# Squares beside the split of x, row scales inside the second product, tables and loads in another order, first state-space step six quarters later

## The chip, the cores and the metric

The kernel runs on all 8 cores of one Trainium2 chip. No core talks to another; each has its own slice of the prompt's queries and one sample. The metric is the device time of the slowest core in microseconds (us). Engines: PE (TensorE, products), DVE (VectorE), ACT (ScalarE), POOL (GpSimd), SP (SyncE, which issues all DMAs in one queue).

## What is computed

One layer of a hybrid decoder for 1024 prompt tokens and 8 samples of 4 tokens, with the same weights:

```python
h = rms_norm(x, norm_pre_mix); proj = h @ w_in        # -> xa | u | q | k | v | gates
ya = rglru_branch(xa, ...)    # conv of width 4, block gates, linear recurrence over time
yb = s5_branch(u, ...)        # complex diagonal state space, 32 groups x 64 states, GELU, GLU
yc = dilated_window_attention(q, k, v, k_past, v_past)
merged = sum(sigmoid(gate_i) * (branch_i @ w_proj_i))
x = x + rms_norm(merged @ w_out)
x = x + rms_norm(relu(rms_norm(x) @ mlp_w1) ** 2 @ mlp_w2)
```

## The kernel before, in words

Features lie on partitions, tokens (1028 = 1024 + 4) on columns. The first part is the *tape*: 22 tiles of `w_in`'s columns (4 of u, 6 of xa, 12 of k and v), each 128 rows wide, over all 1028 tokens. Each tile is 8 k-steps of three products in parts of float32 (`xg_hi`, `xg_lo` by `w_hi`, and `xg_hi` by `w_lo`), in PSUM banks 0 to 2 or 3 to 5 in turn. The weights come by DMA into `w_raw`, ACT writes `w_hi` (`weight_high`), POOL the rest `w_lo` (`weight_low`). x is split in the same way, by ACT (`xg_hi`) and DVE (`xg_lo`). The norm's factor is applied afterwards: squares of x (`x_square`, ACT) are summed into `x_sum` (POOL and DVE), a product with ones sums over partitions (`SQUARES`, PE), ACT takes the root (`x_roots`), DVE the reciprocal `rstd`, and POOL multiplies each tape row with it (`scale(n)`), after ACT has brought the row from PSUM to one of two `stage` slots (`tile_evac(n)`). SP stores the row, and `tile_evac(n)` waits for the store of row n-2, since it writes the same slot.

Between quarters of tiles, steps of the state space (S5) and of the recurrence (LRU) are set by a list, `PROG`. A tick is a quarter of a tile (n, part). `S5_TICK` is the tick of the first `states`; `turn`, `taps`, `states`, `out` of six groups follow in steps of 5 ticks, the recurrence (`gate_r`, `gate_i`, `root`, `scan` of six rows) begins 36 ticks after `S5_TICK` and takes 4 ticks a row. Every engine walks through the same list in its order, and a wait holds all that is behind it on its engine. The S5 tables come from a long chain of small DVE operations (`s5_angles`, powers, `turns`, `output_table`) and from POOL's `input_table`; SP lays u out for them (`u_ready`, `u_load`). `gate_set` gives the gates' PSUM banks: those of the tile that is not being computed. At `s5_end` SP issues, in this order, the S5 outputs, the recurrence's rows, the key cache and value cache (2.7 MB each), and a k and v row. Behind the tape come the core's own columns: q, gates, attention, projections and the MLP (`own` products).

Of the kernel before, what the change touches and what calls it, by code (L numbers as in the profile page):

```python
# [17 lines left out]
ALU = mybir.AluOpType  # L18
# [6 lines left out]
KD = D // P  # L25
T = 1024
# [83 lines left out]
TAPE_SLOTS, GATE_SLOTS, LATE_SLOTS = (0, 1), (0, 1, 2), (0, 1, 3, 4, 5, 6)  # L110
HL_S = 4
SUMS = 3
SQ_RING, SQ_POOL = 4, 5


def raw_slot(i):
# [54 lines left out]
    SIDE.setdefault(tick, []).append(item)  # L171


S5_TICK, S5_STEP = 25, 5
for _c in range(S5_N):
    _t = S5_TICK + S5_STEP * _c
    _at(_t - (4 if _c else 3), "turn", _c)
# [79 lines left out]
def hybrid_layer(nc, t):  # L257
    v, s, pe, gp = nc.vector, nc.scalar, nc.tensor, nc.gpsimd
    with ExitStack() as ctx:
# [204 lines left out]
        y_stored, ya_out = sem("y_stored"), sem("ya_out")  # L464


        SQUARES = [(slice(0, 512), ps[:, 6, :]), (slice(512, T), ps[:, 7, :]), (slice(T, N), ps[:, 5, 512 - TS:512])]
        halves = [slice(NST * a, NST * a + NST) for a in range(2)]


# [34 lines left out]
        def _(sy):  # L505
# [89 lines left out]
            for item in PROG:  # L595
                name, n = item[:2]
                if name == "tile" and item[2] == 0:
                    weight(n + RAW - 1)
                elif name == "tile" and item[2] == 3:
                    if n:  # L600
                        store(n - 1)
                    if n == T_U + 1:
                        u_ready()
                    if n == NTAPE - 1:
                        store(n)
                elif name == "taps":
                    sy.wait_ge(s5_kpad, n + 1)
                    wait(sy, s5_out, n - 1)
                    for tau in range(L):
                        off = (L - 1 - tau) * GC  # L610
                        nj = S5_JS[n][1]
                        sy.dma_start(toep[tau * GC:(tau + 1) * GC, n % 2, 0:2 * nj], kpad[:, 0:2 * nj, off:off + P]).then_inc(toep_in[n % 2], 16)
                elif name == "out" and n + 2 < S5_N:
                    u_load(n + 2)
                elif name == "s5_end":
                    s5_end()
                elif name == "root" and n + 2 < T_XA:
                    lru_load(n + 2)
                elif name == "h_parts":
                    for i in range(NTAPE + RAW - 1, NTAPE + RAW + 2):  # L620
                        weight(i)

                    sy.wait_ge(mm_done, NTAPE)
                    tape_stored(NTAPE - 1)
                    sy.wait_ge(lru_mm, 2 * T_XA)
                    for x, row in enumerate((R_K, R_V)):
                        sy.dma_start(kvn[:, x], t["keep"][row:row + HP, :, T:N].rearrange("h p n -> p h n")).then_inc(new_in, 16)
                    pair_load(1)
                    for dst, table in ((bias, "bias"), (sbias, "sbias"), (omask, "omask"), (tsel, "tsel")):
                        sy.dma_start(dst[:], t[table]).then_inc(tab_in, 16)  # L630
                    sy.wait_ge(y_out, 16 * L)
                    sy.dma_start(zr[:], t["y5_d"].rearrange("(k p) n -> p k n", p=P)).then_inc(z_in, 16)
                elif name == "own" and LAST_TILE[n] < I_GLU:
                    i = LAST_TILE[n] + RAW + 2
                    if i < I_GLU + RAW:
                        weight(i)
                elif name == "s_scores":
                    pair_load(2)
                elif name == "pv" and n + 3 < HP:
                    pair_load(n + 3)  # L640
                elif name == "late_loads":
                    sy.wait_ge(lru_h, T_XA)
                    sy.dma_start(t["ya"], ya[:]).then_inc(ya_out, 16)

                    sy.wait_ge(low_made["h"], len(K_PAIRS))
                    sy.wait_ge(whole_made["h"], len(K_PAIRS))
                    sy.dma_start(x_own[:], t["x"][:, :, F0:N]).then_inc(x_own_in, 16)
                    for i in range(I_GLU + RAW, NSTREAM):
                        if i == I_GLU + RAW:

                            sy.wait_ge(sa_pv, 1)
                            sy.wait_ge(at_pv, HP)
                        if i == I_OUT + RAW + RAW_S:

                            sy.wait_ge(merged_n, 2 * KD)
                        weight(i)
# [9 lines left out]
        def _(pool):  # L666
# [57 lines left out]
                                 ones[:, 0:1].unsqueeze(2).broadcast_to([P, RES, FAR]), ALU.mult).then_inc(at_far, 1)  # L724


            def add_square(k):
                pool.wait_ge(x_squared, k + 1)
                step(gp.tensor_tensor(x_sum[:], x_sq[:, 0] if k == 1 else x_sum[:], x_sq[:, k % SQ_RING], ALU.add))
                pool.sem_inc(x_added, 1)  # L730

            weight_low(0)
            weight_low(1)
            for k in range(1, SQ_POOL):
                add_square(k)
            weight_low(2)
            made = 2

            def weights_to(i):
                nonlocal made  # L740
                while made < i:
                    made += 1
                    if split(made) and low_on_pool(made):
                        weight_low(made)

            for item in PROG:
                name, n = item[:2]
                if name == "tile" and item[2] == 0 and n:
                    if n == 3:

                        scale(0)
                    weights_to(n + 1)
                if name == "tile" and item[2] == 1 and n > 2:
                    if n == 3:
                        scale(1)
                    scale(n - 1)
                elif name == "tile" and item[2] == 2 and n in (3, 4):
                    input_table(n - 3)
                elif name == "states" and n + 2 < S5_N:
                    input_table(n + 2)  # L760
                elif name == "root":
# [28 lines left out]
        def _(act):  # L790
# [18 lines left out]
            for k in range(KD):  # L809
                act.wait_ge(x_in[k], 16)  # L810
                s.activation(xg_hi[:, k], x_raw[:, k], ACT.Copy, scale=gains[:, 0, k:k + 1]).then_inc(x_hi, 1)
                if k == 0:
                    weight_high(0)
                if k == 5:
                    weight_high(1)
            act.wait_ge(s5_par_in, 64)
            s.activation(s5_t[:, 0], s5_in[:, 2], ACT.Tanh, scale=1.0 / 16).then_inc(a5, 1)
            for k in range(KD // 2):
                x_square(k)
            act.wait_ge(d5p, 1)  # L820
            s.activation(s5_t[:, 4], s5_t[:, 2], ACT.Tanh, scale=0.5).then_inc(a5, 1)
            s.activation(s5_t[:, 5], s5_t[:, 3], ACT.Sin).then_inc(a5, 1)
            s.activation(s5_t[:, 6], s5_t[:, 3], ACT.Sin, scale=0.5).then_inc(a5, 1)
            for k in range(KD // 2, KD):
                x_square(k)

            def x_roots():
                act.wait_ge(x_total, 1)
# [73 lines left out]
            for item in PROG:  # L902
                name, n = item[:2]
                if name == "tile" and item[2] == 0 and n:
                    weights_to(n + 1)
                elif name == "tile" and item[2] == 3:
                    tile_evac(n)
                    if n == 1:
                        x_roots()
                elif name == "turn":  # L910
                    j0, nj = S5_JS[n]
                    act.wait_ge(s5_turned, n + 1)
# [104 lines left out]
        def _(dve):  # L1017
# [72 lines left out]
            def s5_angles():  # L1090
# [13 lines left out]
                    stt(tiny(7), tiny(8), -part, tiny(7), ALU.mult, ALU.add)  # L1104
                v.tensor_scalar(tiny(3), tiny(7), 3.1415925, -3.1415925, ALU.min, ALU.max).then_inc(d5p, 1)

            dve.wait_ge(gains_in, 16)
            for k in range(KD):
                dve.wait_ge(x_hi, k + 1)
                v.scalar_tensor_tensor(out=xg_lo[:, k], in0=x_raw[:, k], scalar=gains[:, 0, k:k + 1], in1=xg_hi[:, k].bitcast(F32),  # L1110
                                       op0=ALU.mult, op1=ALU.subtract).then_inc(x_lo, 1)

            s5_angles()

            def last_squares():

                dve.wait_ge(x_squared, KD)
                first, *rest = (x_sq[:, k % SQ_RING] for k in range(SQ_POOL, KD))
                for x in rest:
                    tt(first, first, x, ALU.add)  # L1120
                dve.wait_ge(x_added, SQ_POOL - 1)
                v.tensor_tensor(x_sum[:], x_sum[:], first, ALU.add).then_inc(x_added, 1)

            def root_inverse():
                dve.wait_ge(x_root, 1)
# [32 lines left out]
            for n in range(L):  # L1158
                step.start(v.tensor_copy(pwr[:, :, :, n], pw[:, :, :, L - 1 - n]))
            dve.wait_ge(dve_own, step.n)  # L1160
            last_squares()

            step(v.tensor_copy(tiny(12), tiny(9)))
            for _ in range(3):
# [6 lines left out]
                cmul(m2, m, m, *(tiny(k) for k in range(20, 24)))  # L1171
                m, m2 = m2, m
            unit(*turns[0], tiny(20), tiny(21))
            root_inverse()

            ts(tiny(15), pw[:, 0, :, 1], -1.0, ALU.add)
            ai = pw[:, 1, :, 1]
# [355 lines left out]
        def _(te):  # L1533
# [19 lines left out]
            def tape(n, part):  # L1553
# [7 lines left out]
                    mm = tape_k(n, k)  # L1561
                if part == 3:
                    mm.then_inc(mm_done, 1)
                if n == 2 and part == 0:

                    te.wait_ge(const_in, 16 * 8)
                    te.wait_ge(x_added, SQ_POOL)
                    free(5)
                    for cols, bank in SQUARES:
                        mm = pe.matmul(bank, ones[:], x_sum[:, cols], start=True, stop=True)  # L1570
                    mm.then_inc(x_total, 1)
                    read_by((5, 6, 7), x_root, 1)
                if part == 3:
                    read_by(range(3 * (n % 2), 3 * (n % 2) + 3), evac, n + 1)

# [393 lines left out]
```

## Time and profile before

| | |
|---|---|
| median of 3 runs (lowest to highest) | 821.89 us (821.23 to 838.19) |
| the profiled execution's span, slowest core (core 5) | 823.5 us |
| spans of the 8 cores | 801.3 to 823.5 us |
| busy PE, DVE, POOL, ACT | 643.8, 551.8, 331.2, 321.5 us |
| mean granted TensorE clock of core 5 | 0.856 |

The rows further down are of core 5, in us from its first instruction. Busy time is no bound by itself: the question in each stage is which wait ends last.

### The profile page before, as it was taken

The numbers are of one execution on the slowest core, as the hardware profiler recorded it, in microseconds if no ns is written. First come the engines' busy times: TensorE is split into PE (matmuls) and PEld (weight loads), VectorE is DVE, ScalarE is ACT, GpSimd is POOL, SyncE is SP. The second block draws the span as 40 slices with busy tenths as digits, with TensorE's granted clock in tenths as the row PEclk, the third lists the DMA queues.
The fourth block names the chain that finished last, engine by engine and source line by source line (L and its number), as shares of the span: only waits on it lengthen the run. The fifth ranks groups of instructions, "written<-read, shape, count | busy, mean of one in ns | idle before, by whom it ended". The sixth has DMA issues, their size and how long they took to land.

```text
span 823.5 us, 12211 instructions; the slowest of 8 cores (801.3 to 823.5 us)
## 1 busy us (share of the span) xinstructions
PE 643.8 (78%) x4816; PEld 581.5 (71%) x4816; DVE 551.8 (67%) x873; ACT 321.5 (39%) x542; POOL 331.2 (40%) x168
## 2 busy tenths in 40 slices
PE   3968950778999984878977588999697857787986
PEld 3858840768999983767867446788696747777875
DVE  3799999895463524498986436355124669999986
ACT  3541210112211121666764345346103645556652
POOL 1534943236143240333333513333101555556984
PEclk9989976879889995898988899999887667767998
DMA  8402643024234499722314826454767765667860
GB/s 253 154 1 51 155 66 95 3 53 107 63 75 101 110 33 269 212 103 77 104 52 106 257 88 182 126 179 154 217 193 224 230 230 180 205 206 204 248 215 26
DMA packets 53561, 115.45 MB, mean 140 GB/s; under 512 B 17312, under 2 KB 27552, under 8 KB 53248
## 3 DMA queue, kind: packets, MB, share of 16 engines
q1 hardware_dynamic: 53504, 114.67, 51.2%
q8 instruction: 38, 0.62, 0.3%
q14 instruction: 19, 0.16, 0.1%
HBM read 99.72 MB, written 12.84 MB: 137 GB/s over the span
## 4 chain that ended last, share of the span: by engine, by line
PE 36%; DVE 34%; issue 10%; DMA 9%; ACT 6%; SPq 2%; POOL 2%; DVEq 0%; ACTq 0%
PE ps L1550 13%; PE ps L1692 5%; DMA out_keep<-stage 5%; PE ps L1673 4%; DVE s_t L1021 3%; PE ps L1697 2%; DVE s_t L1055 2%; DVE w L1343 2%; DVE xc L1027 2%; DVE ff_sq L1379 2%; DMA raw_s<-in_w 2%; DMA w_raw<-in_w 2%; DVE lb L1304 2%; DMA x_raw<-in_x 2%; DVE ext_lo L1343 2%
## 5 line engine op out<-in xcount | busy, mean ns | idle before, releaser
L1550 PE MATMUL ps<-xg_hi,w_hi 128*128 128x344 f32 x528 | 126.3, 351 | 27.1 <-POOL w_lo L674 25.2
L674 POOL TENSOR_TENSOR w_lo<-w_raw,w_hi 128x1024 fp32r<-128x1024 f32 x22 | 54.0, 2453 | 182.8 <-ACT w_hi L801 182.5
L1550 PE MATMUL ps<-xg_lo,w_hi 128*128 128x344 f32 x528 | 119.0, 336 | 0.0
L1550 PE MATMUL ps<-xg_hi,w_lo 128*128 128x344 f32 x528 | 117.3, 332 | 0.0
L1550 PEld LDWEIGHTS ps<-xg_hi,w_hi 128*128 128x128 f32 x528 | 95.9, 208 | 30.0 <-POOL w_lo L674 26.0
L1550 PEld LDWEIGHTS ps<-xg_lo,w_hi 128*128 128x128 f32 x528 | 96.3, 204 | 0.0
L1550 PEld LDWEIGHTS ps<-xg_hi,w_lo 128*128 128x128 f32 x528 | 94.5, 201 | 0.0
L674 POOL TENSOR_TENSOR w<-w_raw,w_hi 128x1024 bf16<-128x1024 f32 x15 | 36.7, 2446 | 108.9 <-ACT w_hi L801 108.9
L801 ACT ACTIVATE w_hi<-w_raw 128x1024 fp32r<-128x1024 f32 x52 | 54.5, 1051 | 23.4 <-DMA w_raw<-in_w 23.4
L1692 PE MATMUL ps<-h_hl,w_hi 128*128 128x264 f32 x240 | 42.5, 327 | 18.5 <-DVE sums L1368 9.8
L1368 DVE TENSOR_REDUCE sums<-ps 128x132 f32<-128x264 f32 x72 | 30.7, 427 | 34.7 <-PE ps L1697 34.3
L691 POOL TENSOR_TENSOR stage<-stage,rstd 128x1028 f32<-128x1028 f32 x18 | 49.1, 2726 | 7.6 <-ACT stage L846 7.4
L1692 PEld LDWEIGHTS ps<-h_hl,w_hi 128*128 128x128 f32 x240 | 36.1, 219 | 22.1 <-DVE sums L1368 12.4
L674 POOL TENSOR_TENSOR ext_lo<-raw_h,ext_hi 128x1024 bf16<-128x1024 f32 x14 | 36.8, 2642 | 16.8 <-ACT ext_hi L801 16.8
L1692 PE MATMUL ps<-h_hl,ext_hi 128*128 128x264 f32 x176 | 34.0, 346 | 12.0 <-DVE h_hl L1336 8.4
L845 ACT ACTIVATE stage<-ps 128x688 f32<-128x688 f32 x18 | 13.3, 739 | 73.1 <-PE ps L1550 64.8
L1645 PE MATMUL ps<-xc,lru_w 64*64 64x512 f32 x96 | 16.7, 772 | 31.5 <-DVEq L1286 15.2
L1692 PEld LDWEIGHTS ps<-h_hl,ext_hi 128*128 128x128 f32 x176 | 29.0, 242 | 13.8 <-issue 5.9
L764 POOL TENSOR_SCALAR la<-la 128x1031 f32<-128x1031 f32 x6 | 6.4, 1067 | 78.3 <-DVE la L1295 78.3
L1343 DVE TENSOR_TENSOR w<-w_raw,w_hi 128x1024 bf16<-128x1024 f32 x15 | 24.6, 1642 | 19.8 <-ACT w_hi L801 19.6
L1055 DVE TENSOR_TENSOR t<-ph,ps 128x384 f32<-128x384 f32 (+1 forms) x18 | 8.6, 507 | 43.2 <-PE ps L1613 42.9
L1336 DVE TENSOR_TENSOR hid_hl<-ff_sq,hid_hl 128x132 fp32r<-128x132 f32 x32 | 34.9, 1091 | 1.8 <-ACT hid_hl L857 1.3
(314 smaller groups left out, 1477.7 us busy)
## 6 DMA issues: line engine op xcount, KB each, us to landing
w_raw<-in_w SPq DMA_DIRECT2D x89, 512.0 KB, 5.1
raw_h<-in_w SPq DMA_DIRECT2D x35, 512.0 KB, 5.1
out_keep<-stage SPq DMA_DIRECT2D x18, 514.0 KB, 4.9
w_raw<-in_w SPq DMA_DIRECT2D x13, 384.0 KB, 4.0
x_raw<-in_x SPq DMA_DIRECT2D x8, 514.0 KB, 10.7
raw_s<-in_w SPq DMA_DIRECT2D x8, 512.0 KB, 5.6
lx<-out_keep SPq DMA_DIRECT2D x6, 512.0 KB, 6.3
kv<-out_keep SPq DMA_DIRECT2D x6, 512.0 KB, 5.2
```

Of the source, the lines that this page charges most:

```text
L674: gp.tensor_tensor(lo, raw(i)[:, 0:cols], hi.bitcast(F32), ALU.subtract).then_inc(low_pool, 1)
L691: gp.tensor_tensor(row, row, rstd[:], ALU.mult).then_inc(scaled, 1)
L801: s.activation(flat(parts_of(i)[0])[:, 0:cols], raw(i)[:, 0:cols], ACT.Copy).then_inc(w_half, 1)
L1021: step(v.tensor_tensor(out, a, b, op))
L1055: step.start(v.tensor_tensor(out, a, b, op))
L1336: v.tensor_tensor(to, source, hi.bitcast(F32), ALU.subtract).then_inc(low_made[name], 1)
L1343: v.tensor_tensor(lo, raw(i)[:, 0:cols], hi.bitcast(F32), ALU.subtract).then_inc(low_dve, 1)
L1368: v.tensor_reduce(sums[:, e % SUMS], got, AXIS.X, ALU.add).then_inc(own_sum, 1)
L1550: mm = pe.matmul(set_piece(b, q), w[:, b, k], x[:, k, piece], start=(k == 0 and part == 0), stop=(k == KD - 1 and part == 2))
L1645: pe.matmul(ps[halves[a ^ q], 3 * b + q, :], lru_w[rows, m, cols], xc[m % 2][rows, 512 * q:512 * q + 512], start=True, stop=True)
L1673: mm = pe.matmul(ps[:, BANK[e], 0:M], w[:, w0 + k], WHOLE[kind][:, k], start=(k == 0), stop=(k == kts - 1))
L1692: pe.matmul(ps[:, e % 2, 0:2 * M], w_h[:, w0 + k], hl[:, KD * x + k].rearrange("p a n -> p (a n)"), start=(x == 0 and k == 0), stop=False)
```

## The change

The squares of x are made by ACT between the splits and all summed by DVE between its own (`add_square`, now DVE's); POOL has none. Their product with ones moves from tile 2 into tile 1 (bank 2 in place of 5), the roots go into tile 1's third quarter, the reciprocal ahead of the `turns` chain, and POOL's first scales into tile 2. ACT's S5 waves stand after tile 1's first quarter. POOL's first two input tables go from tiles 3 and 4 to tiles 5 and 6, SP's `u_ready` from tile 5 to tile 4. `S5_TICK` goes from 25 to 31, and with it all steps of the state space and the recurrence.

```diff
--- before.py
+++ after.py
@@ -110,7 +110,7 @@
 TAPE_SLOTS, GATE_SLOTS, LATE_SLOTS = (0, 1), (0, 1, 2), (0, 1, 3, 4, 5, 6)
 HL_S = 4
 SUMS = 3
-SQ_RING, SQ_POOL = 4, 5
+SQ_RING = 4
 def raw_slot(i):
@@ -171,7 +171,7 @@
     SIDE.setdefault(tick, []).append(item)
-S5_TICK, S5_STEP = 25, 5
+S5_TICK, S5_STEP = 31, 5
 for _c in range(S5_N):
     _t = S5_TICK + S5_STEP * _c
     _at(_t - (4 if _c else 3), "turn", _c)
@@ -464,7 +464,7 @@
         y_stored, ya_out = sem("y_stored"), sem("ya_out")
-        SQUARES = [(slice(0, 512), ps[:, 6, :]), (slice(512, T), ps[:, 7, :]), (slice(T, N), ps[:, 5, 512 - TS:512])]
+        SQUARES = [(slice(0, 512), ps[:, 6, :]), (slice(512, T), ps[:, 7, :]), (slice(T, N), ps[:, 2, 512 - TS:512])]
         halves = [slice(NST * a, NST * a + NST) for a in range(2)]
@@ -599,7 +599,7 @@
                 elif name == "tile" and item[2] == 3:
                     if n:
                         store(n - 1)
-                    if n == T_U + 1:
+                    if n == T_U:
                         u_ready()
                     if n == NTAPE - 1:
                         store(n)
@@ -724,17 +724,9 @@
                                  ones[:, 0:1].unsqueeze(2).broadcast_to([P, RES, FAR]), ALU.mult).then_inc(at_far, 1)
-            def add_square(k):
-                pool.wait_ge(x_squared, k + 1)
-                step(gp.tensor_tensor(x_sum[:], x_sq[:, 0] if k == 1 else x_sum[:], x_sq[:, k % SQ_RING], ALU.add))
-                pool.sem_inc(x_added, 1)
             weight_low(0)
             weight_low(1)
-            for k in range(1, SQ_POOL):
-                add_square(k)
-            weight_low(2)
-            made = 2
+            made = 1
             def weights_to(i):
                 nonlocal made
@@ -746,16 +738,13 @@
             for item in PROG:
                 name, n = item[:2]
                 if name == "tile" and item[2] == 0 and n:
-                    if n == 3:
+                    weights_to(n + 1)
+                if name == "tile" and item[2] == 1 and n > 1:
+                    if n == 2:
                         scale(0)
-                    weights_to(n + 1)
-                if name == "tile" and item[2] == 1 and n > 2:
-                    if n == 3:
-                        scale(1)
                     scale(n - 1)
-                elif name == "tile" and item[2] == 2 and n in (3, 4):
-                    input_table(n - 3)
+                elif name == "tile" and item[2] == 2 and n in (5, 6):
+                    input_table(n - 5)
                 elif name == "states" and n + 2 < S5_N:
                     input_table(n + 2)
                 elif name == "root":
@@ -811,18 +800,19 @@
                 s.activation(xg_hi[:, k], x_raw[:, k], ACT.Copy, scale=gains[:, 0, k:k + 1]).then_inc(x_hi, 1)
                 if k == 0:
                     weight_high(0)
+                else:
+                    x_square(k - 1)
                 if k == 5:
                     weight_high(1)
-            act.wait_ge(s5_par_in, 64)
-            s.activation(s5_t[:, 0], s5_in[:, 2], ACT.Tanh, scale=1.0 / 16).then_inc(a5, 1)
-            for k in range(KD // 2):
-                x_square(k)
-            act.wait_ge(d5p, 1)
-            s.activation(s5_t[:, 4], s5_t[:, 2], ACT.Tanh, scale=0.5).then_inc(a5, 1)
-            s.activation(s5_t[:, 5], s5_t[:, 3], ACT.Sin).then_inc(a5, 1)
-            s.activation(s5_t[:, 6], s5_t[:, 3], ACT.Sin, scale=0.5).then_inc(a5, 1)
-            for k in range(KD // 2, KD):
-                x_square(k)
+                    act.wait_ge(s5_par_in, 64)
+                    s.activation(s5_t[:, 0], s5_in[:, 2], ACT.Tanh, scale=1.0 / 16).then_inc(a5, 1)
+            x_square(KD - 1)
+            def s5_waves():
+                act.wait_ge(d5p, 1)
+                s.activation(s5_t[:, 4], s5_t[:, 2], ACT.Tanh, scale=0.5).then_inc(a5, 1)
+                s.activation(s5_t[:, 5], s5_t[:, 3], ACT.Sin).then_inc(a5, 1)
+                s.activation(s5_t[:, 6], s5_t[:, 3], ACT.Sin, scale=0.5).then_inc(a5, 1)
             def x_roots():
                 act.wait_ge(x_total, 1)
@@ -903,10 +893,12 @@
                 name, n = item[:2]
                 if name == "tile" and item[2] == 0 and n:
                     weights_to(n + 1)
+                    if n == 1:
+                        s5_waves()
+                elif name == "tile" and item[2] == 2 and n == 1:
+                    x_roots()
                 elif name == "tile" and item[2] == 3:
                     tile_evac(n)
-                    if n == 1:
-                        x_roots()
                 elif name == "turn":
                     j0, nj = S5_JS[n]
                     act.wait_ge(s5_turned, n + 1)
@@ -1104,22 +1096,23 @@
                     stt(tiny(7), tiny(8), -part, tiny(7), ALU.mult, ALU.add)
                 v.tensor_scalar(tiny(3), tiny(7), 3.1415925, -3.1415925, ALU.min, ALU.max).then_inc(d5p, 1)
+            def add_square(k):
+                dve.wait_ge(x_squared, k + 1)
+                wait(dve, x_added, k - 1)
+                v.tensor_tensor(x_sum[:], x_sq[:, 0] if k == 1 else x_sum[:], x_sq[:, k % SQ_RING], ALU.add).then_inc(x_added, 1)
             dve.wait_ge(gains_in, 16)
             for k in range(KD):
                 dve.wait_ge(x_hi, k + 1)
                 v.scalar_tensor_tensor(out=xg_lo[:, k], in0=x_raw[:, k], scalar=gains[:, 0, k:k + 1], in1=xg_hi[:, k].bitcast(F32),
                                        op0=ALU.mult, op1=ALU.subtract).then_inc(x_lo, 1)
+                if k > 2:
+                    add_square(k - 2)
+            add_square(KD - 2)
+            add_square(KD - 1)
             s5_angles()
-            def last_squares():
-                dve.wait_ge(x_squared, KD)
-                first, *rest = (x_sq[:, k % SQ_RING] for k in range(SQ_POOL, KD))
-                for x in rest:
-                    tt(first, first, x, ALU.add)
-                dve.wait_ge(x_added, SQ_POOL - 1)
-                v.tensor_tensor(x_sum[:], x_sum[:], first, ALU.add).then_inc(x_added, 1)
             def root_inverse():
                 dve.wait_ge(x_root, 1)
@@ -1158,7 +1151,7 @@
             for n in range(L):
                 step.start(v.tensor_copy(pwr[:, :, :, n], pw[:, :, :, L - 1 - n]))
             dve.wait_ge(dve_own, step.n)
-            last_squares()
+            root_inverse()
             step(v.tensor_copy(tiny(12), tiny(9)))
             for _ in range(3):
@@ -1171,7 +1164,6 @@
                 cmul(m2, m, m, *(tiny(k) for k in range(20, 24)))
                 m, m2 = m2, m
             unit(*turns[0], tiny(20), tiny(21))
-            root_inverse()
             ts(tiny(15), pw[:, 0, :, 1], -1.0, ALU.add)
             ai = pw[:, 1, :, 1]
@@ -1561,15 +1553,15 @@
                     mm = tape_k(n, k)
                 if part == 3:
                     mm.then_inc(mm_done, 1)
-                if n == 2 and part == 0:
+                if n == 1 and part == 1:
                     te.wait_ge(const_in, 16 * 8)
-                    te.wait_ge(x_added, SQ_POOL)
-                    free(5)
+                    te.wait_ge(x_added, KD - 1)
+                    free(2)
                     for cols, bank in SQUARES:
                         mm = pe.matmul(bank, ones[:], x_sum[:, cols], start=True, stop=True)
                     mm.then_inc(x_total, 1)
-                    read_by((5, 6, 7), x_root, 1)
+                    read_by((2, 6, 7), x_root, 1)
                 if part == 3:
                     read_by(range(3 * (n % 2), 3 * (n % 2) + 3), evac, n + 1)
```

On DVE, at the program's start, the kernel before has the eight splits of x in one piece, then the S5 angles (`gain`, `s_t`):

```order
L1110 SCALAR_TENSOR_TENSOR xg_lo<-x_raw,gains,xg_hi 128x1028 x8
L1021 TENSOR_TENSOR gain<-gains 128x8
L1024 TENSOR_SCALAR s_t<-s_t 128x16
L1076 RECIPROCAL s_t<-s_t 128x16
L1027 SCALAR_TENSOR_TENSOR s_t<-s_t 128x16
L1021 TENSOR_TENSOR s_t<-s_t 128x16 x3
```

On DVE, at the same place, the kernel with the change has:

```order
L1108 SCALAR_TENSOR_TENSOR xg_lo<-x_raw,gains,xg_hi 128x1028 x4
L1103 TENSOR_TENSOR x_sum<-x_sq 128x1028
L1108 SCALAR_TENSOR_TENSOR xg_lo<-x_raw,gains,xg_hi 128x1028
L1103 TENSOR_TENSOR x_sum<-x_sum,x_sq 128x1028
L1108 SCALAR_TENSOR_TENSOR xg_lo<-x_raw,gains,xg_hi 128x1028
L1103 TENSOR_TENSOR x_sum<-x_sum,x_sq 128x1028
L1108 SCALAR_TENSOR_TENSOR xg_lo<-x_raw,gains,xg_hi 128x1028
L1103 TENSOR_TENSOR x_sum<-x_sum,x_sq 128x1028
L1108 SCALAR_TENSOR_TENSOR xg_lo<-x_raw,gains,xg_hi 128x1028
L1103 TENSOR_TENSOR x_sum<-x_sum,x_sq 128x1028 x3
L1013 TENSOR_TENSOR gain<-gains 128x8
```

Seven additions now stand among and behind the last splits, ahead of the angles.

On ACT, where the recurrence begins, the kernel before has tile 14's evacuation (`stage`), the split of tile 16's weights, then both first gates (`la`, `lx`):

```order
L845 ACTIVATE stage<-ps 128x688
L846 ACTIVATE stage<-ps 128x340
L801 ACTIVATE w_hi<-w_raw 128x1024
L850 ACTIVATE la_112<-ps,lru_half 128x512
L852 ACTIVATE la_112<-ps,lru_half 64x512 x2
L853 ACTIVATE la_112<-ps,lru_half 128x7
L850 ACTIVATE lx_108<-ps,lru_half 128x512
```

On ACT, at the same place, the kernel with the change has tile 15's evacuation, the split of tile 17's weights, tile 16's evacuation, and then the gates:

```order
L835 ACTIVATE stage<-ps 128x688
L836 ACTIVATE stage<-ps 128x340
L790 ACTIVATE w_hi<-w_raw 128x1024
L835 ACTIVATE stage<-ps 128x688
L836 ACTIVATE stage<-ps 128x340
L840 ACTIVATE la_112<-ps,lru_half 128x512
L842 ACTIVATE la_112<-ps,lru_half 64x512 x2
L843 ACTIVATE la_112<-ps,lru_half 128x7
L790 ACTIVATE w_hi<-w_raw 128x1024
L840 ACTIVATE lx_108<-ps,lru_half 128x512
```

An evacuation now stands directly ahead of the first gate, and a weight split between the first gate and the second.

## Rows read from the trace of the kernel before

**Rows 1.** The page's chain that ended last, share by engine
```profile
PE 36%; DVE 34%; issue 10%; DMA 9%; ACT 6%; SPq 2%; POOL 2%; DVEq 0%; ACTq 0%
```

**Rows 2.** Timeline, PE: start us, us, what, xcount [idle before <-releaser]
```profile
48.30 1.22 PE L1550 MATMUL ps<-xg_hi,w_hi 128*128 128x344 f32 x3 [7.12 <-POOL w_lo L674]
79.41 0.74 PE L1550 MATMUL ps<-xg_hi,w_hi 128*128 128x344 f32 x3 [3.18 <-POOL w_lo L674]
...
116.72 1.07 PE L1595 MATMUL ps<-rx,bb 64*16 64x128 f32 x24 [10.16 <-DVEq L1220]
148.38 2.85 PE L1613 MATMUL ps<-uch,wtt 128*64 128x129 f32 x24 [22.91 <-issue]
```

**Rows 3.** Chain in time order (start us, us): one tape tile
```profile
275.36 11.51 PE ps L1550 x72
```

**Rows 4.** Timeline, POOL
```profile
30.36 2.40 POOL L729 TENSOR_TENSOR x_sum<-x_sum,x_sq 128x1028 f32<-128x1028 f32 x1 [0.18 <-POOL x_sum L729]
65.05 3.07 POOL L686 TENSOR_TENSOR stage<-stage,rstd 128x1024 f32<-128x1024 f32 x1
88.92 0.87 POOL L713 TENSOR_TENSOR s_p<-pwr,bb 128x384 f32<-128x384 f32 x1
```

**Rows 5.** Timeline, DVE
```profile
27.83 2.38 DVE L1021 TENSOR_TENSOR gain<-gains 128x8 f32<-128x8 f32 x1
52.94 1.23 DVE L1122 TENSOR_TENSOR x_sum<-x_sum,x_sq 128x1028 f32<-128x1028 f32 x1
58.21 6.58 DVE L1126 RECIPROCAL rstd<-rstd 128x1028 f32<-128x1028 f32 x1
65.06 3.09 DVE L1021 TENSOR_TENSOR s_t<-pw,s_in 128x16 f32<-128x16 f32 x1
87.88 1.00 DVE L1021 TENSOR_TENSOR s_t<-s_t 128x16 f32<-128x16 f32 x1
```

**Rows 6.** Windows: length, busy us (count) PE PEld DVE ACT POOL, clock, DMA, GB/s
```profile
64.80:116.70 51.90, 36.75 (x223) 35.90 (x221) 49.41 (x107) 9.77 (x16) 33.09 (x24) 0.91 0.43 95
116.70:148.10 31.40, 8.75 (x72) 7.96 (x72) 30.17 (x60) 2.08 (x4) 10.59 (x8) 0.61 0.37 83
```

**Rows 7.** Timeline, SP: DMA issues ahead of a tape row's store
```profile
300.12 3.89 SPq L590 DMA_DIRECT2D kc<-in_k_cache  x1
306.65 0.66 SPq L519 DMA_DIRECT2D out_keep<-stage  x1
```

**Rows 8.** Timeline, ACT: first gate's activations, then tile 15's evacuation
```profile
322.92 0.69 ACT L850 ACTIVATE la<-ps,lru_half 128x512 f32<-128x512 f32 x1 [20.66 <-PE ps L1646]
323.62 1.38 ACT L852 ACTIVATE la<-ps,lru_half 64x512 f32<-64x512 f32 x2
325.01 0.27 ACT L853 ACTIVATE la<-ps,lru_half 128x7 f32<-128x7 f32 x1
...
339.18 0.74 ACT L845 ACTIVATE stage<-ps 128x688 f32<-128x688 f32 x1 [5.62 <-DMA out_keep<-stage]
```

**Rows 9.** Timeline, PE: gates (L1645) and tape among them
```profile
320.37 1.99 PE L1645 MATMUL ps<-xc,lru_w 64*64 64x512 f32 x8 [14.52 <-DVEq L1286]
...
340.52 1.98 PE L1645 MATMUL ps<-xc,lru_w 64*64 64x512 f32 x8 [3.17 <-ACT stage L846]
342.88 1.21 PE L1550 MATMUL ps<-xg_hi,w_hi 128*128 128x344 f32 x3
347.64 1.09 PE L1645 MATMUL ps<-xc,lru_w 64*64 64x512 f32 x8
...
385.19 1.99 PE L1645 MATMUL ps<-xc,lru_w 64*64 64x512 f32 x8 [3.02 <-ACT la L853]
```

**Rows 10.** Timeline, DVE, PE and SP where the tape has ended
```profile
437.81 2.31 DVE L1309 TENSOR_TENSOR_SCAN xc<-la,lb 128x1031 f32<-128x1031 f32 x1
445.15 1.19 PE L1692 MATMUL ps<-h_hl,w_hi 128*128 128x264 f32 x5 [4.00 <-DVE h_hl L1336]
449.85 1.01 SPq L627 DMA_DIRECT2D kvn<-out_keep  x2
```

## The prediction

> **What bounds the kernel now.** I read the page's chain first: TensorE (PE) and VectorE (DVE) share it almost evenly [rows 1], so no single engine is the bound and each stage has to be asked which wait ends last in it. For that I took PE's timeline. In the first 150 us PE stands idle 7.1 us before tile 2, 3.2 us before tile 4, 10.2 us before the first `taps` and 22.9 us before the first `states` [rows 2]. A tape tile at full clock takes 11.5 us, its quarter 2.83 us [rows 3]. The last wait is marked "issue", but what comes last there is DVE's copy into `uch`, the end of one long serial chain of tiny operations. DVE's timeline shows why that chain is slow: an operation on 16 columns takes 2.4 to 3.1 us where a GpSimd (POOL) operation is under way [rows 4, 5]. From 64.8 us, when `rstd` is there, to 148.1 us POOL is busy 33.1 + 10.6 = 43.7 us of 83.3 [rows 6]. Later, the six recurrence steps follow each other in 18.8 us on average (gates to gates), and the tape and the last scan end together at 440 to 441 us; the first q product starts at 445.15 [rows 10].
>
> **1. Squares on DVE, beside the split.** Five of eight squares were summed by POOL at 2.40 us each, one product waiting behind them, tile 2's `w_lo` [rows 2, 4]. Now DVE does all seven additions at 1.23 us [rows 5]: 8.6 us instead of 3.7, so +4.9 us on DVE, but the stalls under POOL's four additions (7 to 9 us, [rows 5] shows one of 2.38) go. Tile 0 ends some 2 us later, since the last split waits for two additions more. Tile 2 then starts at about 45.7 with its weights there, not at 48.3. `rstd`: additions end at 34.4, angles 39.8, waves 41.8, powers 48.7, reciprocal 6.58 [rows 5]: 55.2 instead of 64.8. Tile 4 needs the store of row 0 that follows: it comes ten us earlier, at 69.6 and not 79.4 [rows 2]. That is the gain at its largest.
>
> **2. What becomes of these ten us.** The turns chain (4.1 us) now stands behind the reciprocal, not ahead. Between `rstd` and the first `states` DVE has 83.3 − 43.7 = 39.6 us free of POOL, and gets some done under POOL: in a table one operation of 0.17 us takes 1.00 us beside POOL's 0.87 [rows 4, 5]. The bounds are none and about a quarter; I take 0.17, so 39.6 + 7.4 + 4.1 = 51 us of work. The first step stands six quarters later, and PE comes there with tile 8's weights and row 7 asked of POOL ahead: POOL's share of the window grows to about 55 us (6 splits, 8 row scales, 3 tables). 55.2 + 51 + 0.83 × 55 = 151.9 us against 148.4: **+3.6 us**, with PE six quarters (17.0 us) further on. With no progress under POOL it is 154, with a quarter 149.
>
> The Trainium skill ("SBUF — State Buffer", section "SBUF: two separate sides") says that DVE and GpSimd share a port pair as an exclusive lock held for a whole instruction. By that rule alone it is the 154 us, 2 us more; the row of 1.00 us beside 0.87 bears the lock out.
>
> **3. The space between states and recurrence** (172 us, from 148.4 to 320.4, [rows 2, 9]) keeps its order. Only its phase against the tile ends moves: 0 ± 5 us.
>
> **4. The recurrence starts in another phase.** Its first gate moves from quarter 61 (tile 15, part 1) to 67 (tile 16, part 3). The rows of ScalarE (ACT) show what that does: `tile_evac(16)` now stands ahead of the first gate's tanh. It waits for the store of row 14 (same stage slot), which SP issues behind the key and value caches: in the kernel before that place's store was issued at 306.65 and landed 32.5 us later, which held tile 15's evacuation until 339.18 [rows 7, 8], when the first gates had long been done (322.92). Tile 17 uses the first gate's banks and waits for that tanh. So PE, through with the gate at 322.9, idles to 342.7 (store 339.1, evacuation 1.1, tanh 2.36 [rows 8]), in time of before.
>
> **5. Each step is then a loop over PE and ACT.** Tile end, evacuation and table load 2.25, tanh 2.36 [rows 8], handover 0.25, a quarter, the second gate 1.6, three quarters 8.5. PE idles 3.4 us in it, and after idling 3.02 and 3.17 us it came back at half clock: the gate took 1.99 us and not 1.09, and the quarter from 342.88 to 347.64 took 4.76 us, not 2.83 [rows 9]. So 19.75 us a step (17.8 at full clock) against 18.8. From 320.4: 22.1 to the tanh's end, 15.2 for tile 17, 4 × 19.75 = 79, then 20 from the tape's end to the first q product (evacuation, two gates, tanh, exp, root, scan, with no tape beside them): 136.3 against 445.15 − 320.37 = 124.8, **+11.5 us**.
>
> **6. Behind the tape** row 21 is stored before the scan ends, so SP's loads for the attention, at 449.85, 4.7 us behind the first q product [rows 10], start with it: **−4.5 us**.
>
> Sum: 3.6 + 11.5 − 4.5 = +10.6 us on the profiled 823.5 us, 834.1; the median of the runs is 1.6 us lower (821.89), so **832.5 us**. Two per cent is about what a measurement of this kernel can tell from no change: 805.5 to 838.3 us.
>
> **The rivals.** *A, the early ten us survive* (chance 0.25): the recurrence's loop runs at full clock (4 × 1.95 less, 7.8 us) and DVE's chain ends 6 us earlier; 818 to 822 us. For it: DVE decides the loop of before, not PE, and POOL's work falls into DVE's waits. Against it: both waits of 3 us in [rows 9] brought the half clock. *B, the store does not hold tile 16* (0.1): if the caches' loads land earlier, up to 19.8 us of term 4 fall, 813, and with A under 805. Against it: the 5.62 us of [rows 8], and SP's order. *C, slower by over 2%* (0.2): the half clock in the loop lasts through the tile. A quarter then costs 1.93 us more three times a step, 5.8 × 4 = 23 us; it decides from a quarter of that, 5.8 us, on. For it: the clock of 0.61 in the stretch with the long wait [rows 6]. *D, tile 2 still waits for its low part* (0.05), with ACT busy at the waves: up to 7.1 us at tile 2 [rows 2], of which DVE's chain takes all, since it decides at 148: 832 again.
>
> **How the numbers follow.** My forecast has 0.4 and reaches from 824 to 841; the range of 813 to 843 takes in A and most of C and leaves 2 in 10 out. Above 838.3: half of C's neighbours and 0.1 of my own, 0.27. Below 805.5: A and B together, 0.08. Within: 0.65.
>
> **What would show it.** Right: `rstd` near 55 us and tile 4 near 70; the first `states` at 149 to 154; PE idle some 20 us behind the first gate, ended by the evacuation's store; tile ends 19 to 20 us apart; the first q product near 460. Wrong: a first `states` under 145, or a tanh of the first gate that starts with its product.

## The result, and the profile after

The kernel with the change has a median of 838.36 us (837.74 to 848.69, 4 runs). Its runs against those of the kernel before give a ratio of 1.0172, with a 95% interval of 1.0106 to 1.0238: slower by 1.7%. The interval leaves out no change, and it reaches over 2%, so it stays unclear whether the loss is above or below 2%. On the 821.89 us of before that is 836.0 us. In some executions the cores of one die run at a lower clock, and the ratio leaves such runs out (here 848.69 and 837.74 us, and those near 838 us of before); the two runs left of each kernel are 2.0% apart. The profiled execution's span is 835.8 us, 12.3 more than 823.5. The forecast had +10.6 us and a median of 832.5, but held a change beyond its 2% bound for less likely (0.27 slower, 0.08 faster) than one within it (0.65).

The page of the kernel after has this in its head and in the chain that ended last:

```profile
span 835.8 us, 12211 instructions; the slowest of 8 cores (815.7 to 835.8 us)
PE 44%; DVE 24%; issue 10%; DMA 9%; ACT 8%; SPq 5%; POOL 1%; DVEq 0%; ACTq 0%
```

The chain has gone from DVE (34 to 24%) to PE (36 to 44%, [rows 1]): the recurrence, which DVE decided, is decided by PE's and ACT's loop now.

**The early part.** PE's timeline of the kernel after (core 6, the slowest) has these rows where [rows 2] were:

```profile
69.25 0.74 PE L1542 MATMUL ps<-xg_hi,w_hi 128*128 128x344 f32 x3 [1.29 <-POOL w_lo L674]
...
123.48 1.07 PE L1587 MATMUL ps<-rx,bb 64*16 64x128 f32 x24 [13.71 <-DVEq L1212]
151.20 2.85 PE L1605 MATMUL ps<-uch,wtt 128*64 128x129 f32 x24 [18.67 <-issue]
```

DVE's timeline has the reciprocal, which [rows 5] shows from 58.21:

```profile
48.43 6.58 DVE L1119 RECIPROCAL rstd<-rstd 128x1028 f32<-128x1028 f32 x1
```

Tile 2's wait of 7.1 us has gone, `rstd` is there at 55.0 us instead of 64.8, and tile 4 starts at 69.25 instead of 79.41. Yet the first `states` starts at 151.20, against 148.38. The ten us were handed back to the DVE chain: PE waits 13.7 and 18.7 us for it, and is six quarters of the tape further on when it ends. From `rstd` to the first `states` POOL is now busy 54.6 us, against 43.7 in [rows 6], as a row of the windows shows (columns as there):

```profile
55.00:151.20 96.20, 62.53 (x414) 61.19 (x412) 91.86 (x197) 15.83 (x26) 54.61 (x36) 0.83 0.38 90
```

**The start of the recurrence.** SP's, ACT's and PE's timelines of the kernel after:

```profile
313.83 1.82 SPq L590 DMA_DIRECT2D kc<-in_k_cache  x1
...
319.17 0.74 SPq L519 DMA_DIRECT2D out_keep<-stage  x1
```

```profile
349.21 0.74 ACT L835 ACTIVATE stage<-ps 128x688 f32<-128x688 f32 x1 [46.43 <-DMA out_keep<-stage]
349.85 0.45 ACT L836 ACTIVATE stage<-ps 128x340 f32<-128x340 f32 x1
350.18 0.69 ACT L840 ACTIVATE la<-ps,lru_half 128x512 f32<-128x512 f32 x1
```

```profile
326.81 1.98 PE L1637 MATMUL ps<-xc,lru_w 64*64 64x512 f32 x8 [13.45 <-DVEq L1278]
352.80 1.20 PE L1542 MATMUL ps<-xg_hi,w_hi 128*128 128x344 f32 x3 [23.48 <-ACT la L843]
```

The store is issued at 319.17, behind the caches, and lands 30 us later; the median of all such stores in this trace is 6.2 us. ACT stands 46.4 us at tile 16's evacuation, until the store has landed; the first gate's tanh is behind it, and PE waits 23.5 us for that tanh, with a gate done at once at 326.8. In the kernel before ACT waited 5.6 us at this kind of evacuation, with the gates already done [rows 8]. All eight cores of the kernel after show the same wait for the store, and PE's for the tanh behind it is 18.1 to 23.5 us.

**The steps.** ACT's evacuations (the tile ends) and the starts of PE's next tiles, in the kernel after:

```profile
369.33 0.74 ACT L835 ACTIVATE stage<-ps 128x688 f32<-128x688 f32 x1 [2.44 <-PE ps L1542]
...
449.76 0.75 ACT L835 ACTIVATE stage<-ps 128x688 f32<-128x688 f32 x1 [1.41 <-PE ps L1542]
```

```profile
374.44 0.92 PE L1542 MATMUL ps<-xg_hi,w_hi 128*128 128x344 f32 x3 [3.56 <-ACT la L843]
393.98 1.20 PE L1542 MATMUL ps<-xg_hi,w_hi 128*128 128x344 f32 x3 [3.71 <-ACT la L843]
...
434.39 1.20 PE L1542 MATMUL ps<-xg_hi,w_hi 128*128 128x344 f32 x3 [3.71 <-ACT la L843]
```

Four tiles lie between the two evacuations: (449.76 − 369.33) / 4 = 20.1 us a step. PE waits 3.6 to 3.7 us in each for the tanh of the first gate. It comes back at half clock in three of the four (three products in 1.20 us, as behind the wait of [rows 9], against 0.63 at full clock) and falls to it within a us in the first (0.92).

**Behind the tape.** DVE, PE and SP:

```profile
461.65 3.34 DVE L1019 SCALAR_TENSOR_TENSOR lb<-la,lb 128x1031 f32<-128x1031 f32 x1 [1.21 <-POOL la L753]
...
466.17 2.31 DVE L1013 TENSOR_TENSOR la<-la,reset 128x8 f32<-128x8 f32 x1
```

```profile
473.40 2.10 PE L1684 MATMUL ps<-h_hl,w_hi 128*128 128x264 f32 x8 [20.89 <-DVE h_hl L1328]
```

```profile
473.94 1.11 SPq L627 DMA_DIRECT2D kvn<-out_keep  x2
```

The last recurrence row has no tape beside it any more: PE stands idle 20.9 us, and the first q product starts at 473.40 instead of 445.15 [rows 10]. POOL's scale of row 21 and a weight split still run into the scan's operations:

```profile
461.55 2.35 POOL L691 TENSOR_TENSOR stage<-stage,rstd 128x1028 f32<-128x1028 f32 x1
465.07 3.38 POOL L674 TENSOR_TENSOR w<-w_raw,w_hi 128x1024 bf16<-128x1024 f32 x1 [1.17 <-ACT w_hi L790]
```

An operation on 8 columns took 2.31 us beside the second (0.17 a step earlier, without POOL), one on 1031 columns 3.34 us, not 1.23, beside the first.

**All cores.** The slowest core is another one now (6, not 5), so one core against one misleads. The cores of the kernel after:

```profile
core 0: 815.7 us, clock 0.879
core 5: 819.3 us, clock 0.877
core 6: 835.8 us, clock 0.851
core 7: 828.5 us, clock 0.847
```

Core 5 alone went from 823.5 to 819.3 us, with its clock up from 0.856 to 0.877; core 6 from 810.0 to 835.8, with its clock down from 0.890 to 0.851. For each of the 8 cores I took four marks from its timeline: the first `states`, the first gate, the first q product, the end. Means of the stretches over the eight cores, in us:

| stretch | before | after | difference | forecast |
|---|---|---|---|---|
| start to first `states` | 148.4 | 150.4 | +2.0 | +3.6 |
| to the first gate | 169.8 | 165.2 | −4.6 | 0 ± 5 |
| to the first q product | 126.1 | 143.8 | +17.7 | +11.5 |
| to the end | 368.8 | 363.7 | −5.1 | −4.5 |
| span, mean of cores | 813.0 | 823.1 | +10.1 | +10.6 |

The recurrence costs 13.5 us more on core 0, 17.6 on core 3 (126.8 to 144.4), and 13.5 to 20.0 us more on each of the eight: that part hangs on no single core.

The mean of the second row hides two groups. From the first `states` to the first gate the six cores 0 to 5 are 4.7 to 14.3 us shorter, 9.0 in the mean; cores 6 and 7 are 8.2 and 8.7 us longer, at a granted clock of 0.78 where both had 0.90 before. Windows of core 5 before, core 5 after and core 6 after:

```profile
148.38:320.37 171.99, 148.10 (x1150) 141.75 (x1150) 94.87 (x179) 31.00 (x54) 58.60 (x36) 0.88 0.50 80
148.50:309.60 161.10, 144.57 (x1151) 138.24 (x1151) 86.51 (x179) 28.95 (x51) 53.14 (x34) 0.91 0.47 86
151.20:326.81 175.61, 158.63 (x1150) 151.78 (x1151) 85.34 (x179) 28.93 (x51) 53.24 (x34) 0.78 0.57 76
```

The spans divide in the same way: +5.0 us in the mean of cores 0 to 5, +25.8 and +25.4 us on cores 6 and 7. The 1.7% is that of the slowest core, and cores 6 and 7 carry most of it: the slowest of the other six has 825.7 us, 2.2 more than the slowest of before.

### The profile page after: what moved, and what is told of

It reads as the page before. It is cut to its first block, busy times and chain, and to the rows that moved or that the text cites. A ratio compares the mean times of both kernels' runs of the same rounds, so it can differ in the third digit from the quotient of the medians.

```text
span 835.8 us, 12211 instructions; the slowest of 8 cores (815.7 to 835.8 us)
## 1 busy us (share of the span) xinstructions
PE 631.4 (76%) x4816; PEld 572.7 (69%) x4816; DVE 538.9 (64%) x877; ACT 322.0 (39%) x542; POOL 323.3 (39%) x164
## 4 chain that ended last, share of the span: by engine, by line
PE 44%; DVE 24%; issue 10%; DMA 9%; ACT 8%; SPq 5%; POOL 1%; DVEq 0%; ACTq 0%
PE ps L1542 21%; PE ps L1684 5%; DMA out_keep<-stage 4%; DVE s_t L1047 3%; DVE s_t L1013 3%; PE ps L1665 3%; DMA w_raw<-in_w 3%; PE ps L1689 2%; DVE ext_lo L1335 2%; DVE ff_sq L1371 2%; PE ps L1745 1%; DMA x_raw<-in_x 1%; DVE hid_hl L1328 1%; PE ps L1789 1%; PE ps L1605 1%
## 5 line engine op out<-in xcount | busy, mean ns | idle before, releaser
L1542 PE MATMUL ps<-xg_hi,w_hi 128*128 128x344 f32 x528 | 128.7, 357 | 56.6 <-ACT la L843 38.2
L1542 PEld LDWEIGHTS ps<-xg_hi,w_hi 128*128 128x128 f32 x528 | 98.2, 215 | 60.2 <-issue 39.8
L1542 PE MATMUL ps<-xg_lo,w_hi 128*128 128x344 f32 x528 | 123.9, 348 | 0.0
L1542 PE MATMUL ps<-xg_hi,w_lo 128*128 128x344 f32 x528 | 121.4, 342 | 0.0
L1542 PEld LDWEIGHTS ps<-xg_lo,w_hi 128*128 128x128 f32 x528 | 100.9, 216 | 0.0
L1542 PEld LDWEIGHTS ps<-xg_hi,w_lo 128*128 128x128 f32 x528 | 99.0, 212 | 0.0
L1684 PE MATMUL ps<-h_hl,w_hi 128*128 128x264 f32 x240 | 41.0, 318 | 37.6 <-DVE h_hl L1328 20.9
L1684 PEld LDWEIGHTS ps<-h_hl,w_hi 128*128 128x128 f32 x240 | 35.1, 213 | 40.4 <-issue 25.7
L1684 PE MATMUL ps<-h_hl,ext_hi 128*128 128x264 f32 x176 | 30.7, 319 | 17.5 <-DVE sums L1360 9.1
L674 POOL TENSOR_TENSOR ext_lo<-raw_h,ext_hi 128x1024 bf16<-128x1024 f32 x14 | 36.7, 2634 | 17.7 <-ACT ext_hi L790 17.7
L1684 PEld LDWEIGHTS ps<-h_hl,ext_hi 128*128 128x128 f32 x176 | 25.6, 210 | 19.6 <-DVE sums L1360 10.2
L1019 DVE SCALAR_TENSOR_TENSOR xc<-lx,lru_par,xc 128x1031 f32<-128x1031 f32 x18 | 35.3, 1964 | 0.6
L1285 DVE SCALAR_TENSOR_TENSOR xc<-lx,xc 128x1031 f32<-128x1031 f32 x6 | 7.4, 1233 | 37.7 <-ACT lx L843 37.7
## 6 DMA issues: line engine op xcount, KB each, us to landing
x_raw<-in_x SPq DMA_DIRECT2D x8, 514.0 KB, 10.1
```

The source lines that it names most:

```text
L674: gp.tensor_tensor(lo, raw(i)[:, 0:cols], hi.bitcast(F32), ALU.subtract).then_inc(low_pool, 1)
L1019: step(v.scalar_tensor_tensor(out=out, in0=a, scalar=x, in1=b, op0=op, op1=op2))
L1542: mm = pe.matmul(set_piece(b, q), w[:, b, k], x[:, k, piece], start=(k == 0 and part == 0), stop=(k == KD - 1 and part == 2))
L1684: pe.matmul(ps[:, e % 2, 0:2 * M], w_h[:, w0 + k], hl[:, KD * x + k].rearrange("p a n -> p (a n)"), start=(x == 0 and k == 0), stop=False)
```

## The experiments

None was run. What stands above and below is read from two traces, and no part of the change was tried alone. Four things are therefore argued, or open, and not shown by a run:

- that the recurrence alone makes the loss. The kernel before with `S5_TICK` at 31 and nothing else, and the change with `S5_TICK` back at 25, would tell it: by the table the first should lose the 17 us of the recurrence, the second should not have them.
- that the store behind the caches is what costs at the recurrence's start. Issuing the caches' loads behind row 14's store, with all else as in the change, should end the first gate's tanh up to 20 us earlier, if DVE's first rows then keep pace.
- which ticks would serve. With the first gate in part 1 or 2 of a tile, as before, the evacuation stands behind both gates. `S5_TICK` at 29 or 33 keeps the phase of 25 and might keep the early part's gain; it was not tried.
- whether the low clock of cores 6 and 7 comes from the change. In all four runs of the kernel after these two have the lowest clocks (0.814 to 0.851, the other six 0.868 to 0.882), but of the kernel before only one execution's clocks are on record. More executions of both kernels in turn would tell.

## Why the prediction was right or wrong

**The call of no clear change: wrong.** The time fell into the range (836.0 to 838.4 us, in 813 to 843), and the sum had the sign right, but the likeliest case was a time that can't be told from no change (0.65), and the measured interval begins at +1.1%. The step that failed is the last one, "two per cent is about what a measurement of this kernel can tell": the interval here is ± 0.7%, so a sum of +1.3% was a change to be forecast as such. The chance of 0.27 for slower was held down by a bound that was too wide.

**That the sum nearly fits is luck.** +10.1 us over the eight cores stands against +10.6, but the recurrence was 6.2 us dearer than forecast and step 3, put at nothing, 4.6 us cheaper, and that −4.6 is itself −9.0 on six cores with +8.5 on two of a lower clock. On cores 0 to 5 alone the four stretches are +2.0, −9.0, +17.1 and −5.2 us, together +5.0.

**Step 5, the recurrence, was mis-sized.** The term was +11.5 us; the eight cores show +17.7, the slowest core +21.8 (146.6 against 124.8). On core 6 the 146.6 us are 25.7 from the first gate to the tanh's end (22.1 forecast), 16.8 to the evacuation of tile 17 (15.2), 80.4 for four steps (79) and 23.6 to the first q product (20), which is the whole of the 10.3 us above the forecast's 136.3:

- the tanh ends late, as the store was issued only 7.6 us ahead of the first gate (319.17 against 326.81), not 13.7 as in the kernel before (306.65 against 320.37); it took 30.0 us from its issue to the evacuation, no longer than before's 32.5.
- in tile 17 and in the steps the quarter behind PE's wait took 5.1 to 5.4 us in four of five cases, not 4.76 (4.5 in the other).
- the last part was the clean miss: the 20 us were summed from durations without POOL, though step 2 had made just this lock the reason of the whole early stretch. Row 21's scale and a weight split cost 2.1 us each there.

**Step 1 was right to a us:** `rstd` 55.0 (55.2), tile 4 at 69.25 (69.6), and tile 2 without a wait.

**Step 2 was right in its mechanism, and large by 1 to 2 us:** the first `states` at 151.2 on the slowest core (151.9), +2.0 us over the cores (+3.6), with POOL busy 54.6 us in that window (55). Its bound "with a quarter 149" was summed wrongly: 55.2 + 39.6 + 10.9 + 4.1 + 0.75 × 55 is 151.1. The rule of the Trainium skill ("SBUF — State Buffer", section "SBUF: two separate sides") taken alone gave 154; some work does get done under POOL. The two rows beside POOL behind the tape speak for its lock again.

**Step 3 was wrong: nothing was put for this stretch, and it moved on every core.** It is 9.0 us shorter on cores 0 to 5, outside the 0 ± 5 us on all but core 0, and 8.5 us longer on cores 6 and 7. On core 5 the order is kept, as forecast, but the waits are not: PE waits 3.6 us in place of 7.6 for DVE at the steps' products and 11.2 in place of 14.5 at the first gate, and is 3.5 us less busy at a clock of 0.91, not 0.88. DVE does as many operations (179) in 8.4 us less, with POOL 5.5 us less busy. Which part of the change does this is not shown. On core 6 the lower clock overrides it: PE is busy 158.6 us, against 144.6 on core 5.

**Step 4 was right in place, cause and size:** tile 16's evacuation held by the store, 23.5 us of PE's idle time, and 18.1 to 23.5 over the cores, where some 20 stood in the forecast. Rival B, that the store doesn't hold it, falls.

**Step 6 came as forecast in the mean:** SP's loads start 0.5 us behind the first q product and no longer 4.7, and the rest is 5.1 us shorter over the cores (−4.5), though from 1.5 us longer to 12.2 us shorter on single ones. On the slowest core it is 16 us shorter (362.4 against 378.4), with a granted clock of 0.90 behind 460 us; core 5 of before had 0.84 from 445 us on. How much of that is the longer idle time ahead of it, I can't tell from two executions.

Rival A falls: the loop did not run at full clock. Rival C, a half clock through the whole tile, falls too: the steps would have been over 25 us. Rival D, a wait at tile 2, did not happen.

## What to carry to other kernels

A step that is moved in a list of steps moves every wait that it has behind it on its engine: here six quarters put an evacuation, which waits for a store behind 5 MB of loads, ahead of the first gate of a recurrence, and let the tape end before the recurrence did. Ask of an early gain who the next chain's owner is: ten us won at tile 4 brought the first `states` no earlier, since DVE's chain decides there, and what was paid for them stood elsewhere. Hold a forecast against its terms and against each core, as a sum can agree because two errors cancel. And a forecast should be set against the interval that the measurement of this kernel can give, not against the bound of a verdict.

## What was not expected of the hardware

The cores of one die carry the loss unevenly: cores 6 and 7 went from clocks of 0.890 and 0.890 to 0.851 and 0.847 and from 810.0 and 803.1 to 835.8 and 828.5 us, where the other six changed by −4.2 to +14.4. On both the clock falls in one stretch above all, from the first `states` to the first gate (0.90 to 0.78), while cores 4 and 5 of the same die have 0.90 and 0.91 there. The slowest core of after has 12.4 us less busy PE than that of before (631.4 against 643.8 us), at nearly the same clock (0.851 and 0.856). With one profiled execution of each kernel this stays an observation.
